# Splitting weight slots ahead of the score maxima in two attention loops

### Which function is being tuned?

```python
def diff_attend(q, k, v, lam, scale):
    s = jnp.einsum('bqhmd,bkhmd->bhmqk', q, k).astype(jnp.float32) * scale
    p = jax.nn.softmax(s, axis=-1)
    a = (p[:, :, 0] - lam * p[:, :, 1]).astype(v.dtype)
    return jnp.einsum('bhqk,bkhv->bqhv', a, v)
...
    for l in range(DEPTH):
        o_na = neighbourhood_attend(na_q, na_k, na_v, cna_k, cna_v, na_rpb[l])
        o_mla = blocked_queries(lambda qb: softmax_attend(qb, m_k_all, m_v_all, MLA_SCALE), m_q)
        o_diff = blocked_queries(lambda qb: diff_attend(qb, d_k_all, d_v_all, lam, DIFF_SCALE), d_q)
        x_new = x + gate[:, None] * merge_branches(o_na, o_mla, o_diff, z, gm, w_br[l], w_out[l])
...
def merge_branches(o_na, o_mla, o_diff, z, gm, w_br_l, w_out_l):
    y = (jax.nn.sigmoid(g_na) * ((o_na * jax.nn.silu(z_na)) @ w_br_l[0])
         + jax.nn.sigmoid(g_mla) * ((o_mla * jax.nn.silu(z_mla)) @ w_br_l[1])
         + jax.nn.sigmoid(g_diff) * ((o_diff * jax.nn.silu(z_diff)) @ w_br_l[2]))
    return y @ w_out_l
```

### What was edited?

In the loops of VectorE in `attend_pairs` and `attend_maps` the split of the filler's next weight slots is moved from behind the maxima of unit n + 1 to ahead of them. The work and its semaphores stay the same. In the first pair attention of a layer the slots that the call names belong to GpSimd, and the call issues nothing on VectorE.

```diff
@@ attend_pairs, block.vector
                 for n in range(N):
+                    b.split_weights(dve, "dve", fill.lead(start(n)))
                     if n + 1 < N:
                         maxima(n + 1)
-                    b.split_weights(dve, "dve", fill.lead(start(n)))
                     if n:
                         gate(n - 1)
                     if n + 1 < N:
@@ attend_maps, block.vector
                 for n in range(N):
                     gq, h = units[n]
+                    b.split_weights(dve, "dve", fill.lead(start(n)))
                     if n + 1 < N:
                         maxima(n + 1)
-                    b.split_weights(dve, "dve", fill.lead(start(n)))
-                    if n + 1 < N:
                         combine(n + 1)
                     if gq and h == 0:
                         finish(gq - 1)
```

### What does the profiler show before the change?

How to read it: one execution, slowest core, us unless ns; L and a number is a source line. 1 busy time by engine, 2 the same in 40 slices (tenths; PEclk the granted TensorE clock), 3 DMA queues, 4 the chain that set the end, 5 groups by cost and what they waited for, 6 DMA issues and landing times. The chain is left out here.

```text
span 2389.0 us, 35019 instructions
## 1 busy us (share of the span) xinstructions
PE 2311.5 (97%) x13712; PEld 1913.3 (80%) x13712; DVE 1568.6 (66%) x2382; ACT 1215.3 (51%) x2092; POOL 426.2 (18%) x275
## 2 busy tenths in 40 slices
PE   8998999999999999999999999999999989999999
PEld 5776788887889888699998767777777878778878
DVE  5967979768766666687675464643576355574675
ACT  2656544323328334567454355763366244676374
POOL 0000000000006444000002431005201136404301
PEclk9999999999999999999999999999999999999999
DMA  9734527666545332356664231223222233334344
GB/s 319 235 107 154 156 80 212 183 196 184 154 129 141 89 89 80 112 161 184 189 179 117 72 91 55 63 54 94 71 71 76 84 95 94 113 94 124 85 119 133
DMA packets 419339, 301.01 MB, mean 126 GB/s; under 512 B 13442, under 2 KB 389352, under 8 KB 419176
## 3 DMA queue, kind: packets, MB, share of 16 engines
q1 hardware_dynamic: 418064, 298.33, 43.3%
q10 hardware_dynamic: 1112, 0.44, 0.1%
HBM read 297.68 MB, written 1.05 MB: 125 GB/s over the span
## 5 line engine op out<-in xcount | busy, mean ns | idle before, releaser
L241 ACT ACTIVATE weights_hi<-wslots 128x1024 fp32r<-128x1024 f32 (+1 forms) x408 | 425.4, 1047 | 217.1 <-PE psum L304 182.0
L304 PE MATMUL psum<-input_hi,weights_hi 128*128 128x512 f32 (+1 forms) x1376 | 487.6, 354 | 1.7 <-POOL weights_lo L251 0.7
L304 PE MATMUL psum<-input_hi,weights_lo 128*128 128x512 f32 (+1 forms) x1376 | 475.5, 346 | 0.0
L304 PE MATMUL psum<-input_lo,weights_hi 128*128 128x512 f32 (+1 forms) x1376 | 475.1, 345 | 0.0
L251 POOL TENSOR_TENSOR weights_lo<-wslots,weights_hi 128x1024 fp32r<-128x1024 f32 (+1 forms) x131 | 313.3, 2398 | 585.5 <-ACT weights_hi L241 585.1
L251 DVE TENSOR_TENSOR weights_lo<-wslots,weights_hi 128x1024 fp32r<-128x1024 f32 x274 | 335.0, 1233 | 117.1 <-ACT weights_hi L241 116.3
L304 PEld LDWEIGHTS psum<-input_hi,weights_hi 128*128 128x128 f32 x1376 | 259.4, 189 | 43.3 <-issue 7.0
L304 PEld LDWEIGHTS psum<-input_lo,weights_hi 128*128 128x128 f32 x1376 | 259.6, 189 | 34.4 <-issue 2.9
L304 PEld LDWEIGHTS psum<-input_hi,weights_lo 128*128 128x128 f32 x1376 | 259.2, 188 | 33.0
L304 PE MATMUL psum<-ffn_hidden_hi,weights_hi 128*128 128x512 f32 (+1 forms) x512 | 172.6, 337 | 0.0
L304 PE MATMUL psum<-ffn_hidden_hi,weights_lo 128*128 128x512 f32 (+1 forms) x512 | 170.9, 334 | 0.0
(11 more groups left out here) (602 smaller groups left out, 4876.4 us busy)
## 6 DMA issues: line engine op xcount, KB each, us to landing
wslots<-w_in SPq DMA_DIRECT2D x130, 512.0 KB, 4.0
wslots<-ffn_w SPq DMA_DIRECT2D x128, 512.0 KB, 4.6
wslots<-ssd_w_in SPq DMA_DIRECT2D x49, 512.0 KB, 4.0
wslots<-ada_w SPq DMA_DIRECT2D x32, 512.0 KB, 4.7
h<-w_ada SPq DMA_DIRECT2D x28, 512.0 KB, 4.3
wslots<-gla_w_in SPq DMA_DIRECT2D x24, 512.0 KB, 5.1
input_raw<-ada_w SPq DMA_DIRECT2D x24, 512.0 KB, 4.0
ada_slab<-ada_w SPq DMA_DIRECT2D x24, 512.0 KB, 3.9
```

Of the source, the lines that this page charges most:

```text
L241: act.activation(self.high(self.whi_r, n), self.slot(n), ACT.Copy)\
L304: ins = pe.matmul(out_of(self.bank(g)), l, r, start=first and i == 0, stop=last and i == len(pairs) - 1, skip_group_check=not (first and l ...
```

### How long did it take before?

| | before |
|---|---|
| median of 3 runs | 2391.54 us (2391.08 to 2395.6) |
| profiled execution | 2391.08 us, span 2389.0 us |
| TensorE matmul busy | 2311.5 us (97%) |
| VectorE busy | 1568.6 us (66%) |
| ScalarE busy | 1215.3 us (51%) |
| GpSimd busy | 426.2 us (18%) |
| TensorE idle before the map attention's transposes (L4262) until VectorE's combination, layer 0 | 1.2 us, once |
| the same, layer 1 | 0.5 us, once |

### What did the forecast say?

The prediction took TensorE (97% busy) to bound the kernel. Its losses, 1.2 + 1.3 + 1.5 + 0.5 = 4.5 us at most, were taken as 3 us, giving 2394.5 us, range 2390.5 to 2399.0.

### Did it help?

New time over old: 1.0052, so slower.

| | before | after |
|---|---|---|
| median | 2393.44 us (2391.08 to 2398.06, 6 runs, the 3 shown before among them) | 2405.38 us (2402.24 to 2409.41, 6 runs) |
| ratio to before | | 1.0052, 95% interval 1.0041 to 1.0063 |
| profiled execution | 2391.08 us, span 2389.0 us | 2403.07 us, span 2400.9 us |

The account below looks back on a forecast made before the run.

Parts of the forecast that it names:

- TensorE bounds the span: Whole kernel: TensorE is 97% busy, so reordering VectorE matters only where TensorE waits for VectorE.
- The steady pair attention neither gains nor loses: Pair attention with mixing products: splitting first fills VectorE's 2.72 us idle time; no TensorE wait there names a split.
- 0.5 us at its start in layer 1: First units of layer 1's second pair attention: 0.5 us added to the loss.
- The start of the map attention loses 1.2 to 1.3 us: First units of each map attention: two splits delay maxima about 2.1 us; TensorE loses 1.2 us, in layer 1 1.3.
- the second unit of layer 1 another 1.5 us: Layer 1's map attention, second unit: maxima wait for a late rounding and two splits, about 1.5 us more.
- Later units lose nothing: Units after the first ones: nothing added, since delays of 1 to 2 us fit the slack before the next transposes.
- the forecast's sum: Losses at the stage starts added up: 1.2 + 1.3 + 1.5 + 0.5 = 4.5 us at most, taken as 3 us.
- The strongest way to the other side: Both layers: earlier combinations and slots remove TensorE's 1.2 and 0.5 us waits for the combination, giving about 2389.5 us.

### Why was the forecast wrong: the delays did not fit into slack, they closed a ring?

**Main cause.** The change made VectorE and ScalarE wait for each other in turn, in the map attention of the second block's layer 1. Splitting first means that the maxima of a unit wait for a split, the split waits for ScalarE's rounding of that slot, the rounding stands in ScalarE's order behind the exponentials of the unit before, and those wait for their maxima. A unit is 128 queries with one head, and VectorE's loop has one pass for each. Two units around this ring take 14.88 us, against 13.27 us of TensorE's work on them. That stage took 79.9 us instead of 69.1, 10.8 us more; the four changed stages together lost 15.7 us in the trace, and the kernel's median rose by 11.9 us (ratio 1.0052, interval 1.0041 to 1.0063). With the change in the map attention alone the ratio was 1.0040 (1.0020 to 1.0059) and the stage 79.7 us; with the change in the pair attention alone 1.0005 (0.9988 to 1.0022) and 69.1 us.

**TensorE bounds the span, so look where it waits for VectorE: right, but not enough.** It was read from the kernel before that TensorE waited 1.2 and 0.5 us there. Where it doesn't wait before, that says nothing about how near the other engines are to its pace. VectorE was busy for 55.0 of the 70 us from 2262 to 2332 us and ScalarE for 50.7 us. Those two shares add to more than one, and that is the sign that was missed: if the change made them take turns all the time, they couldn't both fit. It is a warning and no estimate, as the two still overlap in part: the 105.7 us of work went into a stage of 79.9 us.

**The steady pair attention neither gains nor loses, but for 0.5 us at its start in layer 1: nearly right.** The split does fill the idle time before the maxima in layer 0, and that stage lost 1.1 us of 113.9. In layer 1 it lost 2.0 us. There TensorE waited 0.93 and 1.01 us for exponentials in the first units, where before it had waited 1.34 us, once, for a weight slot. The margin behind them is thin: the ring took 14.77 us for two units, TensorE's work 15.1 us.

**The start of the map attention loses 1.2 to 1.3 us, and the second unit of layer 1 another 1.5 us: the mechanism was right, the size about right.** The maxima of layer 1's unit 1 were delayed by the two splits as forecast (they began at 2275.05 us, straight behind the splits), and the combination of unit 1 came 1.2 us later than before in both layers. TensorE's loss from it had another part. With only the first pass of layer 1's loop changed, TensorE was 2.3 us late from unit 2 on. There it waited 2.31 us for the exponentials of unit 1 before the scores of unit 2, but at the start of the stage only 0.51 instead of 2.15 us for the first weight slot to be split: its waits in sum grew by 0.14 us. Of the 2.3 us, 1.7 are the delay, as an estimate: the combination of unit 2 ended 22.26 us after the start of the stage, and in the kernel before its transposes had begun at 20.63 us. The remaining 0.6 us go with a granted clock of 0.50 from 2277.0 to 2280.3 us, where it had been 1.00. For the second unit, where 1.5 us were forecast, the loss was 1.7 us in the kernel after, and 0.9 us with all passes but the first changed.

**Later units lose nothing, as delays of 1 to 2 us fit the slack before the next transposes: this step failed.** In the forecast's sum these units stood with nothing. In the kernel after they cost 6.7 us of layer 1's map attention: TensorE was 2.9 us late in unit 2 and 9.6 us at its first product behind the last unit. The step treated each delay as one that ends with its unit. But a late maximum makes late exponentials, they make a late rounding, and that one holds up the next unit's splits and maxima: the delay is handed on, and the next pair adds its own. In the kernel after the transposes were late by 1.2 us in unit 1, 2.9 in unit 2, 4.6 in unit 4, 6.5 in unit 6 and 8.4 in unit 7. When the first pass was left as it was and all later ones were changed, 7.5 us stayed in the stage, so the loss is not a mis-sized start. In layer 0's map attention the step did hold: the transposes were 1.5 us late in unit 2 and still 1.5 us in unit 14.

**It is the ring's length that costs.** With the split put first only in the passes of layer 1's map attention that split two freshly rounded slots, VectorE waited the same 1.6 us for the rounding, but the first period of two units was 13.31 us, TensorE's pace, and the stage lost 2.9 us. With it put first only in the passes that split one slot rounded earlier, the transposes of units 2 to 6 kept their distance from those of the kernel before. Both together gave 14.87 us. The difference of 1.56 us is the single split of 1.55 us.

**VectorE's order is what turns it into a wait.** The Trainium skill, "PSUM — Partial Sum Buffer", section "Engine vs sequencer instructions", says that the queues of ScalarE, VectorE and GpSimd are strict FIFO. The trace of the kernel after agrees: the maxima at 2283.40 us stood behind a split that had waited 1.59 us for the rounding, though the rows of their scores had ended by 2279.05 us.

**The strongest way to the other side, combinations and slots that come earlier and take TensorE's waits of 1.2 and 0.5 us off: half of it came, and gave nothing.** The first slot did come earlier in layer 1's map attention, and TensorE's wait for it fell from 2.15 to 0.51 us, but the later exponentials took that back. No combination was earlier. The split had been hidden under the exponentials, 1.39 us in which VectorE now idles in every unit (10.0 us in eight waits).

**What stays open.** Behind the last unit of layer 1's map attention TensorE idles for about 3 us and starts again. From there to the end of the stage 9.52 us passed instead of 8.32, with a granted clock of 0.68 instead of 0.79; it was 0.69 with the map attention alone changed, 0.80 with only the later or only the odd passes of this loop changed, and 1.00 with only the first or only the even ones. TensorE's idle just before was 3.1 us before and 3.3 us after. So 1.2 of the 10.8 us is a lower clock in a stretch that the change doesn't touch, and no run here tells what set it. The kernel after also had a clock of 0.50 from 2279.3 to 2282.6 us, but behind it TensorE still waited 0.16 us for the combination of unit 2, so that stretch delayed nothing. Of the 1.8 us of layer 0's map attention the clock has a part as well: in its first 20 us it was 0.83 instead of 0.91, and three kernels with that clock that left this stage as it was took 117.3 to 117.7 us, against 116.5 before and 118.2 after. With the map attention alone changed the stage took 119.1 us at a clock of 0.85. So the change itself costs 0.5 to 1.8 us there.

### What carries over to other kernels?

Before an instruction is moved ahead of another in an engine's order, follow the semaphores from what it waits for back to the engine itself; if the way passes through something that now stands behind it, a ring is made, and its length has to be summed over a whole period and compared with the period of the engine that sets the pace. Slack read from one unit holds only for a delay that isn't handed on to the next unit. Work that can wait belongs into the time in which the engine waits for another's result, here the split under the exponentials: there it cost no steady unit anything, though at the start of the stage TensorE waited 2.15 us for a slot. When a small loss is read from a trace, the granted clock of the same stretch is read beside it: here it moved unedited stages by up to 1.2 us.

### What did the runs show of the hardware that was not expected?

In layer 1's map attention the split of a single weight slot took up to 1.65 us where it took 1.22 us before. Timeline of GpSimd in the kernel after:

```profile
2288.21 2.40 POOL L4188 TENSOR_TENSOR h<-h,mix_tmp 128x256 f32<-128x256 f32 x2 [34.10 <-DVE mix_tmp L4180]
```

In the kernel before these two additions took 1.41 us. Moved ahead of the maxima, the split falls right behind VectorE's mixing product and so beside GpSimd's additions, which use the same product. When the maxima stood there instead (the split put first in the odd passes only) the additions took 1.42 us, and the split behind the maxima 1.22 us. The Trainium skill, "SBUF — State Buffer", section "Who interferes with whom", says that a VectorE instruction with two SBUF inputs contends with a GpSimd instruction that reads SBUF, and that a `tensor_reduce` never does on trn2. Both fit: 1.0 us more for the additions and 0.4 us more for the split, and nothing beside the reductions. The first of the two additions took 0.72 us as before and the second 1.72 us, so the two engines' work went in turns. Of the 1.55 us that the single split added to the ring, about 0.4 us is this.

ScalarE's change of tables, from the exponential to the sigmoid, took 1.30 us in all, from the load at 2293.26 us to the sigmoid at 2294.56 us, with the copy before it ended at 2293.24 us. The Trainium skill, "ScalarE: Activation LUTs", section "What ACT_TABLE_LOAD costs", gives 1283 ns for the load, which the rows show, and another 1380 ns for a drain, which they don't: the measurement decides, and the ring's sum uses 1.30 us.
